# The residual rows spilled during the experts, the eighth expert's gate/up weights in their place

## Chip, cores and metric

One core of a Trainium2 chip runs the whole program. The metric is device time in microseconds (us) of one execution. Times and spans below come from the median of three runs and from one profiled execution.

## What is computed

Two blocks over 512 tokens of width 1024, in float32. The first is attention, pooling and an MLP. The second ends in a mixture of experts, and that is the part that matters here:

```python
x = x + gate_m * hybrid_mixer(h, ...)                  # the residual rows, X
h = rmsnorm(x, norm_ffn) * (1.0 + scale_f) + shift_f
x = x + gate_f * hierarchical_moe(h, ...)              # 32 experts, 2 per token
return rmsnorm(x, norm_final)

for e in range(N_EXPERTS):
    hid = silu(tok @ w_gate[e]) * (tok @ w_up[e])
    out = out + combine[:, e:e + 1] * (hid @ w_down[e])
```

Each token picks two of 32 experts; each expert has gate, up (1024 x 256 each) and down (256 x 1024) weights, 3 MB in all, so that nearly 100 MB of weights are read for 512 tokens.

## The kernel before, in words

**Weights and slots.** An expert's weights are three units of 1 MB: parts 0 and 1 are gate/up (the first and the second half of the 1024 input rows), part 2 is down. I write 7.2 for part 2 of expert 7. A slot of SBUF holds one expert (E_UNIT = 3 x 2048 floats per partition), and there are RING = 7 slots: two in the arena (traces call them `arena`), five in `experts`. Expert b lives in slot `place(b) % 7`, so expert 7 follows expert 0 in slot 0.

**The order of the transfers** is the program order of one engine, SP, that issues all weights. Before the experts it works through a list written out by hand: `expert_part(b, part, signal)` (line 580) issues one unit of the first seven experts, and waits between the calls (lines 586 to 650) hold each unit back until what lay in its place is dead. The part of the list that the change touches is lines 639 to 649: 2.1 and 3.0 once the output projection is done (`unit_done`), 3.2 and 4.1 once the router's logits are done and the h2 rows have landed in memory (`logits`, `hd_out`), and 5.1, 4.2, 5.0 once the rows of block 0 have been gathered (`xg_in[0]`). From expert 7 on `expert_weights(b)` (line 601) issues a whole expert: parts 0 and 1 after gate_up of the slot's last owner (`unit_done`, line 610), part 2 after its down (`m_down`, line 615). A wait of SP holds back every later issue.

**Before the experts.** X holds the residual rows, [128, 4 chunks, 1024]. The second half of each chunk is added by VectorE (`added`, line 1386; `wo2_add` counts 5 to 8 then). TensorE transposes X for the router (line 2291), ScalarE squares and scales it into H2 (line 963, `h2_d`) and stores H2 to memory (line 965, on ACT's DMA queue, `hd_out`). VectorE turns the logits into indices (`idx_d`), and GpSimd (POOL), after waiting for `hd_out` (line 1769) and `idx_d`, gathers the rows of each block of 64 slots from the stored H2 by indirect DMA (line 1776). X is not touched again until the end.

**A block** b is one expert on up to 64 tokens: TensorE transposes the gathered rows (line 2346), VectorE scales and shifts them into XT (`x_copy`, lines 1543 and 1545, each on the whole 128x512), TensorE does gate_up (line 2358, 32 matmuls), ScalarE and VectorE form the hidden values, TensorE does down of the block before (line 2376), VectorE weights the result (line 1560) and POOL scatters it to `y` in memory (line 1780). One more block for overflowing tokens runs ahead of block 16.

**The end.** SP loads `y` in four chunks (line 668) once the scatters up to block 29 have landed. POOL adds a part to X (line 1826), blocks 30 and 31 are placed by matmuls (line 2447), VectorE adds X (line 1621), and after the last norm four chunks are stored.

Of the kernel before, what the change touches and what calls it, by code (L numbers as in the profile page):

```python
# [12 lines left out]
F32 = mybir.dt.float32  # L13
# [5 lines left out]
ALU = mybir.AluOpType  # L19
AX = mybir.AxisListType  # L20

P = 128
S = 512
D = 1024
NC = S // P
KD = D // P
EPS = 1e-6
UNIT = 2048
# [22 lines left out]
RING = 7  # L51
# [27 lines left out]
HALF = D // 2  # L79
# [3 lines left out]
def build(nc, t):  # L83

    ctx = ExitStack()
    with ctx:
# [3 lines left out]
        def sem(name):  # L90
            return ctx.enter_context(nc.semaphore(name))
# [17 lines left out]
        X = sb("x", [P, NC, D])  # L109
# [8 lines left out]
        PS = ctx.enter_context(nc.psum_tensor("ps", [P, 8, 512], F32))  # L118

        def ar(off, n, rows=P):  # L120
            return AR[0:rows, off:off + n]
# [62 lines left out]
        RD = SS[:, 0:8]  # L184
        GMB = ar(17408, 1024)

        GH = ar(12288, 512)
        ROUTE = ar(12800, 280)
        IDXG, IDXS = ar(13080, 52).bitcast(U32), ar(13132, 52).bitcast(U32)
# [40 lines left out]
        SLOTS = [ar(0, E_UNIT), ar(E_UNIT, E_UNIT)] + [EXP[:, x, :] for x in range(RING - 2)]  # L230
# [201 lines left out]
        hn_sq, hn_mm, hn_rt, hn_d, hn_hi, hn_lo = [sem("head_" + x) for x in ("sq", "mean", "root", "gated", "hi", "lo")]  # L432
        gm_in, wo2_chunk, wo2_t, wo2_add = sem("gm_in"), sem("wo2_chunk"), sem("wo2_t"), sem("wo2_add")
        moe_in, wr, logits = [sem(x) for x in ("moe_in", "router_weights", "logits")]
        xr_tr, xr_a, xr_d, h2_d = [sem(x) for x in ("router_x_transposed", "router_x_first", "router_x_last", "h2_scaled")]
        rt_arg, rt_exp = sem("route_arg"), sem("route_exp")
        route_mm, jb_d, route_d, idx_d = [sem("route_" + x) for x in ("mm", "onehots", "experts", "idx")]
# [5 lines left out]
        gu_in = [sem(f"gate_up_in{x}") for x in range(RING - 2)] + loaded  # L443
# [87 lines left out]
        def _(sp):  # L531
# [48 lines left out]
            def expert_part(b, part, signal):  # L580
                w = slice(UNIT * part, UNIT * part + UNIT)
                sp.dma_start(SLOTS[b][:, w], t["w_exp"][b, :, w]).then_inc(signal[b], 16)
# [18 lines left out]
            def expert_weights(b):  # L601
                slot, e = place(b) % RING, t["w_exp"][b, :, :]
                before = place(b) - RING
                if before == OVER_AT:
                    sp.wait_ge(over_step, STEPS * n + 10)
                    before = None
                elif before > OVER_AT:
                    before -= 1
                if b >= RING and before is not None:
                    sp.wait_ge(unit_done, M0 + before + 1)  # L610
                for part in range(2):
                    w = slice(UNIT * part, UNIT * part + UNIT)
                    sp.dma_start(SLOTS[slot][:, w], e[:, w]).then_inc(gu_in[slot], 16)  # L613
                if b >= RING and before is not None:
                    sp.wait_ge(m_down, before + 1)
                sp.dma_start(SLOTS[slot][:, 2 * UNIT:], e[:, 2 * UNIT:]).then_inc(dn_in[slot], 16)
# [19 lines left out]
            expert_part(2, 2, dn_in)  # L636
            expert_part(3, 1, gu_in)
            expert_part(4, 0, gu_in)
            sp.wait_ge(unit_done, M0)
            expert_part(2, 1, gu_in)  # L640
            expert_part(3, 0, gu_in)
            sp.wait_ge(logits, NC)
            sp.wait_ge(hd_out, 16 * NC)
            expert_part(3, 2, dn_in)
            expert_part(4, 1, gu_in)
            sp.wait_ge(xg_in[0], 16)
            expert_part(5, 1, gu_in)
            expert_part(4, 2, dn_in)
            expert_part(5, 0, gu_in)
            for b in range(RING, OVER_AT):  # L650
                expert_weights(b)
            sp.wait_ge(route_d, 1)
# [8 lines left out]
            sp.dma_start(SEL[1], t["tokens"]).then_inc(moe_in, 16)  # L661
            for b in range(OVER_AT, N_EXP):
                expert_weights(b)
            sp.wait_ge(over_y, 16 * n + 16)
            sp.wait_ge(y_out[0], 16 * (N_EXP // 2 - 1))
            sp.wait_ge(y_out[1], 16 * (N_EXP // 2 - 1))
# [352 lines left out]
        def _(dve):  # L1019
# [519 lines left out]
            def x_copy(b, x):  # L1539

                dve.wait_ge(xt_tr, b + 1)
                xt = XT[:, x, :].rearrange("p (c h t) -> p c h t", c=4, h=2)
                dve.tensor_tensor(xt, PS[:, 2 + x, :].rearrange("p (c h t) -> p c h t", c=4, h=2), spread[1], ALU.mult).then_inc(xt_cp, 1)
                dve.wait_ge(xt_cp, 2 * b + 1)
                dve.tensor_tensor(xt, xt, spread[0], ALU.add).then_inc(xt_cp, 1)
# [90 lines left out]
        def _(pool):  # L1636
# [71 lines left out]
            for j in range(3):  # L1708
# [8 lines left out]
                n = J0 + 3 + j  # L1717
# [104 lines left out]
            for b in range(N_EXP - 4, N_EXP - 2):  # L1822
                store(b)
            for c in range(NC):
                pool.wait_ge(chunk_in[c], 32)
                pool.tensor_tensor(X[:, c, :], X[:, c, :], YC[:, c, 0, :], ALU.add).then_inc(chunk_in[c], 1)

        @block.tensor
        def _(pe):
# [520 lines left out]

            def gate_up(b, slot, x, bank, count):

                pe.wait_ge(xt_cp, 2 * b + 2)
                pe.wait_ge(gu_in[slot], count)
                for k in range(KD):
                    h, c = k // 4, k % 4
                    for g in range(2):
                        last = pe.matmul(PS[BLOCK * g:BLOCK * g + BLOCK, bank, 0:256], XT[:, x, P * c + BLOCK * h:P * c + BLOCK * h + BLOCK],  # L2358
                                         SLOTS[slot][:, HALF * k + 256 * g:HALF * k + 256 * g + 256], start=k == 0, stop=k == KD - 1)
                last.then_inc(unit_done, 1)  # L2360

            def h_tr(b, count):
# [302 lines left out]
```

## Time and profile before

| | |
|---|---|
| median of 3 runs | 1348.65 us (1348.15 to 1349.63) |
| the profiled execution | 1349.31 us, of which the span of the trace is 1347.4 us |
| TensorE (PE) busy | 95% of the span |
| VectorE, ScalarE, GpSimd busy | 48%, 29%, 21% |
| moved | 253.41 MB, mean 188 GB/s |
| weights of the experts, SP's queue | 69 + 30 units of 1024 KB, median 22.3 and 20.4 us from issue to landing |

All times of the trace count from the start of the span. A queue's share is the mean busy share of the core's 16 DMA engines. "Landing" is when the transfer's semaphore arrives. An idle engine costs nothing where another sets the end, so the busy shares of this table do not tell which one does.

### The profile page before, as it was taken

The page shows a single profiled execution, that of the slowest core. Times are in us where ns is not written, and L with a number is a line of the kernel's source. Part 1 is how long each engine was busy: PE and PEld are TensorE (multiplying, and loading weights), DVE is VectorE, ACT ScalarE, POOL GpSimd, SP SyncE. Part 2 cuts the span into 40 slices and gives each one's busy share as a digit, 9 for nine tenths or more (in the row PEclk, how much of TensorE's full clock was granted, in tenths as well). Part 3 has the DMA queues.
Part 4 walks back from the last instruction along what each step waited for, and adds up shares of the span by engine and source line. Part 5 has one row for each costly group of instructions (what it writes and reads, how often), then busy time and mean ns, then how long its engine had stood idle before and what let it go on. Part 6 is the DMA issues. An engine that isn't in the chain of part 4 may idle for free.

```text
span 1347.4 us, 17637 instructions
## 1 busy us (share of the span) xinstructions
PE 1279.5 (95%) x7322; PEld 983.3 (73%) x7322; DVE 648.6 (48%) x789; ACT 385.8 (29%) x504; POOL 277.8 (21%) x258
## 2 busy tenths in 40 slices
PE   6999999999999999999999999999989969979986
PEld 5888878877878888888887888777877845534443
DVE  3322633356466365474576722227772446434434
ACT  4222445543242132231325432223322300000003
POOL 1420000003022031130212000173343023323313
PEclk9999999999999999999998999999999979989989
DMA  6522332443425446254351223224005989999996
GB/s 248 195 94 93 110 134 102 146 182 124 158 72 214 152 172 234 93 208 166 125 199 65 91 94 98 90 94 142 2 33 166 365 308 416 417 417 416 418 419 252
DMA packets 45426, 253.41 MB, mean 188 GB/s; under 512 B 9056, under 2 KB 9712, under 8 KB 18220
## 3 DMA queue, kind: packets, MB, share of 16 engines
q1 hardware_dynamic: 36380, 227.99, 44.8%
q0 software_dynamic: 7024, 17.07, 3.4%
q10 hardware_dynamic: 1952, 7.34, 1.4%
q8 instruction: 53, 0.87, 0.3%
q14 instruction: 17, 0.14, 0.0%
HBM read 240.57 MB, written 20.99 MB: 194 GB/s over the span
## 4 chain that ended last, share of the span: by engine, by line
PE 83%; DMA 5%; DVE 5%; issue 3%; ACT 2%; POOL 1%; SPq 1%; POOLq 0%; DVEq 0%; ACTq 0%
PE ps L361 22%; PE ps L363 21%; PE ps L362 21%; PE ps L2358 6%; PE ps L2376 3%; DMA experts<-in_w_exp 2%; PE ps L2193 1%; PE ps L2346 1%; DVE experts L1356 1%; DMA arena<-h,arena 1%; SPq L613 1%; DMA y<-arena 1%; DMA arena<-y 1%; PE ps L1902 1%; DMA ident<-in_ident 0%
## 5 line engine op out<-in xcount | busy, mean ns | idle before, releaser
L346 DVE TENSOR_TENSOR w_low<-raw,w_high 128x2048 fp32r<-128x2048 f32 x81 | 214.4, 2647 | 263.1 <-ACT w_high L342 263.1
L361 PE MATMUL ps<-u_high,w_high 128*128 128x512 f32 (+1 forms) x712 | 279.2, 392 | 1.5 <-DVE u_low L329 1.5
L363 PE MATMUL ps<-u_high,w_low 128*128 128x512 f32 (+1 forms) x712 | 277.4, 390 | 0.0
L362 PE MATMUL ps<-u_low,w_high 128*128 128x512 f32 (+1 forms) x712 | 277.4, 390 | 0.0
L342 ACT ACTIVATE w_high<-raw 128x2048 fp32r<-128x2048 f32 x81 | 154.8, 1911 | 161.1 <-PE ps L363 132.6
L361 PEld LDWEIGHTS ps<-u_high,w_high 128*128 128x128 f32 (+1 forms) x712 | 133.0, 187 | 32.1 <-issue 3.6
L363 PEld LDWEIGHTS ps<-u_high,w_low 128*128 128x128 f32 (+1 forms) x712 | 133.0, 187 | 28.8
L362 PEld LDWEIGHTS ps<-u_low,w_high 128*128 128x128 f32 (+1 forms) x712 | 133.0, 187 | 28.2 <-issue 0.2
L361 PE MATMUL ps<-w_high,v_high 128*128 128x512 f32 x320 | 125.4, 392 | 2.8 <-POOL v_low L1740 2.8
L363 PE MATMUL ps<-w_high,v_low 128*128 128x512 f32 x320 | 124.7, 390 | 0.0
L362 PE MATMUL ps<-w_low,v_high 128*128 128x512 f32 x320 | 124.6, 390 | 0.0
L1694 POOL TENSOR_TENSOR v_low<-arena,v_high 128x1024 fp32r<-128x1024 f32 x16 | 54.0, 3375 | 260.6 <-ACT v_high L813 260.6
L2358 PE MATMUL ps<-experts,arena 128*64 128x256 f32 x704 | 82.5, 388 | 6.4 <-DMA experts<-in_w_exp 5.5
L2358 PEld LDWEIGHTS ps<-experts,arena 128*64 128x64 f32 x704 | 51.8, 139 | 30.7 <-issue 6.1
L361 PE MATMUL ps<-w_high,u_high 128*128 128x512 f32 (+1 forms) x192 | 72.4, 377 | 1.3 <-DVE u_low L1138 1.2
L987 ACT ACTIVATE arena<-ps 128x128 f32<-128x128 f32 x32 | 8.9, 277 | 221.3 <-PE ps L2358 221.3
L363 PE MATMUL ps<-w_high,u_low 128*128 128x512 f32 (+1 forms) x192 | 71.7, 374 | 0.0
L362 PE MATMUL ps<-w_low,u_high 128*128 128x512 f32 (+1 forms) x192 | 71.6, 373 | 0.0
L361 PEld LDWEIGHTS ps<-w_high,v_high 128*128 128x128 f32 x320 | 60.1, 188 | 15.8 <-issue 3.5
L363 PEld LDWEIGHTS ps<-w_high,v_low 128*128 128x128 f32 x320 | 60.1, 188 | 12.6
L362 PEld LDWEIGHTS ps<-w_low,v_high 128*128 128x128 f32 x320 | 60.1, 188 | 12.1
L1550 DVE TENSOR_TENSOR arena<-arena,ps 128x128 f32<-128x128 f32 x32 | 9.2, 287 | 112.0 <-ACT arena L987 112.0
(403 smaller groups left out, 1724.5 us busy)
## 6 DMA issues: line engine op xcount, KB each, us to landing
raw<-in_w SPq DMA_DIRECT2D x82, 1024.0 KB, 5.0
experts<-in_w_exp SPq DMA_DIRECT2D x69, 1024.0 KB, 22.3
arena<-in_w_exp SPq DMA_DIRECT2D x30, 1024.0 KB, 20.4
arena<-in_w_ada SPq DMA_DIRECT2D x24, 1024.0 KB, 4.9
y<-experts ACTq DMA_DIRECT2D x4, 1024.0 KB, 4.8
gates<-arena POOLq DMA_DIRECT2D x16, 256.0 KB, 2.3
arena<-gates POOLq DMA_DIRECT2D x2, 2048.0 KB, 9.5
arena<-y SPq DMA_DIRECT2D x4, 1024.0 KB, 7.8
```

Source lines behind the costliest of these rows:

```text
L342: act.activation(WH[:, 1 - s, :], RAW[:, 1 - s, :], ACT.Copy).then_inc(hi_ready, 1)
L346: dve.tensor_tensor(WL[:, 1 - s, :], RAW[:, 1 - s, :], WH[:, 1 - s, :].bitcast(F32), ALU.subtract).then_inc(lo_ready, 1)
L361: pe.matmul(out, a[0], b[0], start=start, stop=False)
L362: pe.matmul(out, a[0], b[1], start=False, stop=False)
L363: return pe.matmul(out, a[1], b[0], start=False, stop=stop)
L613: sp.dma_start(SLOTS[slot][:, w], e[:, w]).then_inc(gu_in[slot], 16)
L1356: dve.copy_predicated(dst, own, src).then_inc(lvl_a, 1)
L1694: pool.tensor_tensor(VL[:, 2 * s:2 * s + 2, :], SQ[:, s % 2, :, :], VH[:, 2 * s:2 * s + 2, :].bitcast(F32), ALU.subtract).then_inc(hid_lo, 1)
L1902: last = pe.matmul(PS[64 * hh:64 * hh + 64, 4 + pair % 2, P * c:P * c + P], VT[:, kc, 64 * hd:64 * hd + 64], PTB[:, n % 2, x, :], start=(b ...
L2193: last = pe.matmul(out[:, hh, P * c:P * c + P], k_[r, P * c:P * c + P], q_[r, P * c:P * c + P], start=True, stop=True)
L2358: last = pe.matmul(PS[BLOCK * g:BLOCK * g + BLOCK, bank, 0:256], XT[:, x, P * c + BLOCK * h:P * c + BLOCK * h + BLOCK], SLOTS[slot][:, HAL ...
L2376: last = pe.matmul(PS[BLOCK * g:BLOCK * g + BLOCK, 5 + x, :], HT[:, x, BLOCK * k:BLOCK * k + BLOCK], SLOTS[slot][:, w:w + HALF], start=k = ...
```

## The change

X is written to a new tensor `x_mid` in memory, chunk by chunk, after the residual is complete (SP, on the queue of the weights), and read back behind the last expert's weights. In between its 2 MB hold parts 0 and 1 of expert 7 (`NEXT`), which SP issues at the end of the list of the first experts instead of in `expert_weights(7)`; part 2 of expert 7 is issued as before. `gate_up(7)` reads NEXT. Parts 3.2 and 4.1 are issued when the fourth chunk of H2 has been scaled, ahead of the wait for the h2 rows. And `x_copy` of block 0 works in two halves, with gate_up(0) starting on the first.

```diff
+        NEXT = X[:, :, :].rearrange("p c n -> p (c n)")
...
+        x_moves, x_base = gm_in, 16
...
-                if b >= RING and before is not None:
+                if b > RING and before is not None:
                     sp.wait_ge(unit_done, M0 + before + 1)
-                for part in range(2):
+                for part in range(2 * (b != RING)):
...
             expert_part(4, 0, gu_in)
+            for c in range(NC - 1):
+                sp.wait_ge(wo2_add, 5 + c)
+                sp.dma_start(t["x_mid"][P * c:P * c + P, :], X[:, c, :]).then_inc(x_moves, 16)
             sp.wait_ge(unit_done, M0)
             expert_part(2, 1, gu_in)
+            sp.wait_ge(wo2_add, 4 + NC)
+            sp.dma_start(t["x_mid"][P * (NC - 1):S, :], X[:, NC - 1, :]).then_inc(x_moves, 16)
             expert_part(3, 0, gu_in)
+            sp.wait_ge(h2_d, NC)
+            expert_part(3, 2, dn_in)
+            expert_part(4, 1, gu_in)
             sp.wait_ge(logits, NC)
             sp.wait_ge(hd_out, 16 * NC)
-            expert_part(3, 2, dn_in)
-            expert_part(4, 1, gu_in)
             sp.wait_ge(xg_in[0], 16)
             expert_part(5, 1, gu_in)
             expert_part(4, 2, dn_in)
             expert_part(5, 0, gu_in)
+            sp.wait_ge(x_moves, x_base + 16 * NC)
+            sp.wait_ge(xr_tr, NC)
+            for part in range(2):
+                w = slice(UNIT * part, UNIT * part + UNIT)
+                sp.dma_start(NEXT[:, w], t["w_exp"][RING, :, w]).then_inc(x_moves, 16)
...
             for b in range(OVER_AT, N_EXP):
                 expert_weights(b)
+            for c in range(NC):
+                sp.dma_start(X[:, c, :], t["x_mid"][P * c:P * c + P, :]).then_inc(x_moves, 16)
...
+                if b == 0:
+                    for h in range(2):
+                        link(dve.tensor_tensor(xt[:, :, h, :], PS[:, 2 + x, :].rearrange("p (c h t) -> p c h t", c=4, h=2)[:, :, h, :], spread[1][:, :, h, :], ALU.mult))
+                        dve.tensor_tensor(xt[:, :, h, :], xt[:, :, h, :], spread[0][:, :, h, :], ALU.add).then_inc(xt_cp, 1)
+                    return
...
             for c in range(NC):
+                pool.wait_ge(x_moves, x_base + 32 * NC + 32)
                 pool.wait_ge(chunk_in[c], 32)
...
-                pe.wait_ge(xt_cp, 2 * b + 2)
-                pe.wait_ge(gu_in[slot], count)
+                pe.wait_ge(xt_cp, 2 * b + 2 if b else 1)
+                if b == RING:
+                    pe.wait_ge(x_moves, x_base + 16 * NC + 32)
+                else:
+                    pe.wait_ge(gu_in[slot], count - 32 * (slot == 0 and b > RING))
+                weights = NEXT if b == RING else SLOTS[slot]
                 for k in range(KD):
                     h, c = k // 4, k % 4
+                    if b == 0 and k == 4:
+                        pe.wait_ge(xt_cp, 2)
```

## Rows read from the trace of the kernel before

**Rows 1.** Page, slices: GB/s moved in each of 40 equal slices of the span.

```profile
GB/s 248 195 94 93 110 134 102 146 182 124 158 72 214 152 172 234 93 208 166 125 199 65 91 94 98 90 94 142 2 33 166 365 308 416 417 417 416 418 419 252
```

**Rows 2.** Chain that ended last, 1260 to 1348: start us, us, what.

```profile
1283.30 29.76 DMA experts<-in_w_exp
...
1313.19 3.67 PE ps L2358 x32
...
1321.51 2.43 DMA y<-arena
...
1324.02 0.33 SPq L668
```

**Rows 3.** Waits of PE, 1090 to 1347: total us, times, longest us.

```profile
PE ps L2358 <- DMA experts<-in_w_exp: 5.5, 4, 2.4
```

**Rows 4.** Busy us by stretch; last: PE clock, DMA share, GB/s.

```profile
1067.00:1068.00 1.00, 1.00 (x8) 0.91 (x8) 0.00 (x0) 1.00 (x3) 0.60 (x2) 1.00 0.08 33
...
1081.00:1082.00 1.00, 0.03 (x2) 0.00 (x0) 0.86 (x3) 0.01 (x1) 0.00 (x0) 0.50 0.13 49
...
1105.00:1106.00 1.00, 1.00 (x8) 0.26 (x4) 0.96 (x2) 0.00 (x0) 0.00 (x0) 1.00 0.00 0
...
1108.00:1313.00 205.00, 189.19 (x1327) 99.58 (x1323) 90.41 (x208) 8.04 (x29) 61.08 (x64) 0.97 1.02 416
...
1318.00:1319.00 1.00, 1.00 (x8) 0.15 (x4) 0.97 (x2) 0.00 (x0) 0.00 (x0) 1.00 0.57 229
...
1322.00:1323.00 1.00, 1.00 (x12) 0.83 (x10) 0.00 (x0) 0.00 (x0) 0.48 (x1) 1.00 0.04 16
```

**Rows 5.** Timeline of SP: start us, us, line, DMA, how many.

```profile
1082.26 0.80 SPq L582 DMA_DIRECT2D experts<-in_w_exp  x2
...
1098.00 0.80 SPq L613 DMA_DIRECT2D arena<-in_w_exp  x2
1106.47 0.33 SPq L616 DMA_DIRECT2D arena<-in_w_exp  x1
...
1293.98 2.16 SPq L616 DMA_DIRECT2D experts<-in_w_exp  x1
```

**Rows 6.** DMA view, 1090 to 1106.4, then 1106.5 to 1323: packets, MB, share.

```profile
q1 hardware_dynamic: 720, 5.24, 82.2%
...
q1 hardware_dynamic: 11088, 79.96, 89.3%
```

**Rows 7.** Timelines of DVE and ACT before the experts.

```profile
1071.11 0.69 DVE L1386 TENSOR_TENSOR x<-x,arena 128x512 f32<-128x512 f32 x1
...
1076.69 0.33 ACTq L965 DMA_DIRECT2D h<-experts  x1
```

**Rows 8.** Chain that ended last, 1052 to 1110.

```profile
1084.63 0.04 POOLq L1776
...
1085.48 4.36 DMA arena<-h,arena
...
1091.11 0.70 DVE arena L1543
...
1092.58 5.40 PE ps L2358 x32
```

**Rows 9.** Us to landing: issues at 1068.3, 1076.69; gathers; issues at 1293.98, 1324.02.

```profile
h<-experts ACTq DMA_DIRECT2D x1, 512.0 KB, 2.6
...
h<-experts ACTq DMA_DIRECT2D x1, 512.0 KB, 5.5
...
DMA to landing us min/median/max: 2.5/7.0/8.4
...
experts<-in_w_exp SPq DMA_DIRECT2D x1, 1024.0 KB, 29.2
...
arena<-y SPq DMA_DIRECT2D x1, 1024.0 KB, 4.7
```

**Rows 10.** All 32 scatters (line 1780), us to landing.

```profile
DMA to landing us min/median/max: 2.4/6.7/7.7
```

**Rows 11.** Timeline of DVE: a 128x256 operation that reads PSUM.

```profile
1081.07 0.42 DVE L1471 TENSOR_TENSOR arena<-arena,ps 128x256 f32<-128x256 f32 x1
```

More of the change, by code:

```diff
@@ L2351, in gate_up @@
             def gate_up(b, slot, x, bank, count):
-                pe.wait_ge(xt_cp, 2 * b + 2)
-                pe.wait_ge(gu_in[slot], count)
+                pe.wait_ge(xt_cp, 2 * b + 2 if b else 1)
[4 more added lines that the diff above has]
+                weights = NEXT if b == RING else SLOTS[slot]
                 for k in range(KD):
                     h, c = k // 4, k % 4
+                    if b == 0 and k == 4:
+                        pe.wait_ge(xt_cp, 2)
                     for g in range(2):
                         last = pe.matmul(PS[BLOCK * g:BLOCK * g + BLOCK, bank, 0:256], XT[:, x, P * c + BLOCK * h:P * c + BLOCK * h + BLOCK],
-                                         SLOTS[slot][:, HALF * k + 256 * g:HALF * k + 256 * g + 256], start=k == 0, stop=k == KD - 1)
+                                         weights[:, HALF * k + 256 * g:HALF * k + 256 * g + 256], start=k == 0, stop=k == KD - 1)
                 last.then_inc(unit_done, 1)
@@ L2658 @@
     aps["gates"] = nc.dram_tensor("gates", [2, P, 8, S], F32, kind="Internal").ap()
+    aps["x_mid"] = nc.dram_tensor("x_mid", [S, D], F32, kind="Internal").ap()
     aps["h2"] = nc.dram_tensor("h2", [S, D], F32, kind="Internal").ap()
```

## The prediction

> **What bounds the kernel now.** I began with the page's slices: the last quarter of the span moves 416 to 419 GB/s without a pause [rows 1], the experts' stage. The chain of waits says what that traffic holds up at the end: the second gate/up unit of expert 30 is 29.76 us under way, lands at 1313.06 and releases the matmuls at 1313.19; then come down(29), the scatter of its rows (2.43 us), the loads of y, and the finish [rows 2]. The list of waits agrees: the gate/up matmuls wait 5.5 us on weights in the `experts` slots alone [rows 3]. So the end hangs on the transfers, not on TensorE.
>
> Next question: since when do the transfers run without a hole? The busy times by stretch show a share of 1.02 from 1108 to 1313, but 0.00 at 1105 to 1106, 0.13 at 1081 to 1082 and 0.08 at 1067 to 1068 [rows 4]. SP's timeline explains the last hole: 7.0 and 7.1 (gate/up of expert 7; I write expert.part) are issued at 1098.00 and are through before 1105; 7.2 goes out at 1106.47, because line 615 waits for down(0), and 8.0 and 8.1 stand behind it in program order [rows 5]. I call that moment t0. At t0 the queue is **empty**. Everything that SP issues after it, 79.96 MB, runs back to back until the end [rows 4, 6]. Hence: time = t0 + (bytes issued behind t0) / 417 GB/s + tail.
>
> **The change, part by part.**
>
> *Expert 7's gate/up moved ahead of t0.* One would hope for 2 x 1.05 MB / 417 GB/s = 5.0 us. But 7.0 and 7.1 already lie ahead of t0. Between 1090 and 1106.4 the queue carries 5.24 MB, five units: 5.1, 4.2, 5.0, then 7.0 and 7.1 [rows 6]. After the change the same five are in that stretch, two of them into X. SP then stands at the same wait for down(0), 7.2 first, 8.0 behind. Bytes behind t0 are unchanged, the hole ahead of it merely grows. Worth **0.0** in itself. The new wait of gate_up(7) costs nothing: the units are issued at about 1091 and needed some 45 us later. Ends: 0 to -5.0; I take 0, since the empty queue at 1105 excludes that earlier bytes shorten what follows.
>
> *Spill of X (2.1 MB, 5.0 us of DMA).* Chunks 0 to 2 go out as soon as their residual is added, behind weights that run until about 1066; the fourth is complete at 1071.8 [rows 7]. SP idles there, so four issues at about 0.4 us cost nothing. 3.0, behind the fourth's wait, leaves 1.5 us later and is wanted 40 us later: nothing. The 5.0 us fill the hole at 1067 (about 2.6 us wide) and push back the rest.
>
> *3.2 and 4.1 earlier.* Before, they leave at 1082.26 [rows 5], when the h2 rows have landed; now at h2_d = 4, about 1076.7. That closes the hole at 1081 (about 2.8 us to 1083.8). Two holes closed are 5.4 us, one spill added 5.0: the backlog ends at 1089.2 - 0.4, less perhaps 0.6 for the slow starts beside the first hole, so at **1088.2**, one us sooner. Who minds? The gather of block 0's rows: issued 1085.48, 4.36 us, while an undisturbed one takes 2.5 [rows 8, 9]; it ended as 4.1 ended. I take -0.9; ends -1.9 (undisturbed) and, below, +2.7.
>
> *Who is late next: the h2 rows.* POOL waits for hd_out and for the indices; the indices came last, at 1084.63 [rows 8]. The fourth store is issued at 1076.69 and takes 5.5 us against 2.6 for the first [rows 7, 9]: 1.3 us of the surplus is the third store ahead of it in its own queue (0.52 MB), the rest waiting beside 2.1 and 3.0. Now about 1 MB of older units and 2.1 MB of 3.2 and 4.1 stand beside it. Ends: 1082.2 as before, or after all of the backlog, 1088.2 + 1.0 = 1089.2. I take the middle, 1085.7: one us behind the indices. That costs little, for the gather then ends in the quiet after 1088.2: 1085.7 + 0.8 + 2.5 = 1089.0, the same -0.9. The Trainium skill (DMA: Bandwidth & Descriptors, "Queues, rings and completion order") says that each DMA engine takes turns between queues, packet by packet. By it the store, whose rows are 4 KB against the weights' 8 KB, would get a third of the bytes and land near 1085.6; the sum would stay, and the upper end could not occur.
>
> *First x copy in halves.* Now 0.70 + 0.70 us between the transposes and gate_up(0), the first of them at 1091.11 [rows 8]. A 128x256 operation takes 0.42 [rows 11], so the first half is ready after about 0.84 with its link: **-0.6**. The second half is done 0.9 us later, and the first 16 matmuls take half of 5.40, 2.7 us: hidden. Everything up to down(0) is one chain on TensorE, so it all reaches t0. Ends -0.3 to -0.7.
>
> *t0 moves* by -0.9 - 0.6 = **-1.5** us, and the whole stretch with it.
>
> *Reload of X (2.1 MB) behind the last unit.* On average the engines are free early: share 0.57 at 1318. But 0.04 is left at 1322, one straggling engine [rows 4], and 31.2 lands only at 1293.98 + 29.2 = 1323.2 [rows 5, 9]. The reload is behind it on each engine: 2.1 MB at 417 GB/s is 5.0 us, so the straggler is through at 1328.2. Chunk 0 of y landed at 1324.02 + 4.7 = 1328.7, having started 2.5 us before, at 1326.2 [rows 2, 9]. On the straggler it now starts 2.0 us later, and the other chunks follow it at 2.5 us each: **+2.0**. The scatter shares engines with the reload too; under full load its kind needs 6.7 against 2.4 [rows 10], but here only the last part of the reload is beside it, so it takes perhaps 1 us, hidden under these 2.0. Ends: 0 (all engines even) to +4.3 (scatter as under full load). The four issues are free, SP idles until 1324. POOL's new wait for X is over before y lands.
>
> *The rest.* A few more semaphore tests on POOL, SP and TensorE, hundredths of a us each (the MOVE of POOL's queue at 1084.63 took 0.04 [rows 8]), most of them beside work. gate_up(0) takes 5.40 us against 3.67 for a late one [rows 2, 8]; I let that whole stretch move with the chain and price no change in it.
>
> **Sum:** -1.5 + 2.0 = +0.5 us. The profiled execution took 1349.31 us (span 1347.4), 0.66 above the median 1348.65; the shift is applied to the median: **1349.1**.
>
> **Rivals.** What a measurement can tell from no change is about 0.2%, 2.7 us.
> - *Slower: the h2 rows are starved.* Place: hd_out at line 1769. If the ACT queue gets next to nothing beside a full SP queue, the stores land at 1089.2, the gather ends at 1089.2 + 0.8 + 2.5 = 1092.5, 2.7 late. 2.7 - 0.6 + 2.0 = +4.1: **1352.8**. It decides against my case once hd_out lands after about 1087.5. For it: 5.5 against 2.6 with little left beside it. Against: 1.3 of the 2.9 us are the third store, so the weights cost it little over 1.5. 0.18.
> - *The hoped-for gain.* If something I misread lets work issued after t0 start in the hole, up to 5.0 us come on top: **1344.1**. Against it stands the 0.00 at 1105. 0.10.
> - *The tail is hidden.* The stragglers are even this time, or the reload runs on engines that are free: no 2.0. **1347.1**, and 1346.1 with an undisturbed gather. 0.17, a third of it beyond the 0.2%.
> - *It doesn't do what it says*: X isn't free in time and gate_up(7) stalls. The spills end by 1077, the units are asked for 14 us later. 0.01.
> - My case: 0.54.
>
> **How the numbers follow.** Faster: 0.10 + 0.05 + 0.02 from my own spread = 0.17. Slower: 0.18 + 0.01 = 0.19. Within 0.2%: 0.64. The range runs from a part of the hoped-for gain, 1345.2, to the starved rows, 1352.8.
>
> **What would show it.** Right: the share of DMA is 0.00 again for over 2 us just before 7.2 is issued; that issue at about 1105.0; from it to the end of gate/up(30) as long as before, 206.6 us; gather(0) near 3.4 us; gate_up(0) 0.9 us after its transposes instead of 1.5; chunk 0 of y some 6.7 us after its issue instead of 4.7, with 31.2 and the reload visible until about 1327. Wrong: that stretch of 206.6 us shorter by several us would make the hoped-for gain true; gather(0) issued after 1087 would mean starved rows; chunk 0 of y in 4.7 us, a hidden tail.

## The result and the profile after

| | before | after |
|---|---|---|
| median of 14 runs each | 1348.66 us | 1353.10 us |
| ratio | | 1.0034, 95% interval 1.0026 to 1.0041 |
| span of the profiled execution | 1347.4 us | 1352.0 us |

The change makes the kernel slower by 0.34%, 4.4 us, clear of the 0.2% that a measurement can tell. The most likely case of the prediction (+0.5 us, no difference) was wrong; of its rivals the one on the slower side, the starved h2 rows, gave 1352.8.

The profile of after, chain that ended last (start us, us, what), first around the start of the experts:

```profile
1075.18 10.80 DMA h<-experts
...
1086.85 2.96 DMA arena<-h,arena
...
1091.08 0.43 DVE arena L1560
...
1092.01 6.60 PE ps L2385 x32
...
1107.07 0.26 PE ps L2392
```

The fourth h2 store, 5.5 us before [rows 9], takes 10.80, and the chain now runs through it: before, the indices released the gather [rows 8]. The gather itself is quick, 2.96 instead of 4.36. gate_up(0) starts 1.04 us after its transposes instead of 1.58, but lasts 6.60 instead of 5.40.

SP's timeline of after, with 7.2 at 1107.11 and the reload behind 31.2:

```profile
1107.11 0.33 SPq L618 DMA_DIRECT2D arena<-in_w_exp  x1
...
1295.78 2.17 SPq L618 DMA_DIRECT2D experts<-in_w_exp  x1
1297.99 9.64 SPq L678 DMA_DIRECT2D x<-x_mid  x4
1327.73 2.06 SPq L683 DMA_DIRECT2D arena<-y  x4
```

Busy times by stretch of after (the last three columns: granted clock, DMA share, GB/s):

```profile
1067.00:1068.00 1.00, 1.00 (x7) 0.80 (x6) 0.00 (x0) 0.82 (x1) 0.00 (x0) 1.00 1.00 410
...
1106.00:1107.00 1.00, 1.00 (x6) 0.14 (x3) 0.88 (x2) 0.00 (x0) 0.00 (x0) 1.00 0.00 0
1108.00:1313.00 205.00, 188.44 (x1333) 98.64 (x1329) 90.49 (x209) 8.03 (x29) 61.73 (x64) 0.98 1.02 416
1322.00:1323.00 1.00, 1.00 (x14) 0.79 (x12) 0.00 (x0) 0.00 (x0) 0.81 (x1) 1.00 0.86 352
1326.00:1327.00 1.00, 1.00 (x6) 0.26 (x3) 0.20 (x2) 0.90 (x2) 0.00 (x0) 1.00 0.27 107
1334.00:1335.00 1.00, 1.00 (x4) 0.20 (x2) 0.00 (x0) 0.00 (x0) 0.98 (x1) 0.50 1.01 426
```

Against [rows 4]: the hole at 1067 is full (share 1.00), the share before t0 is 0.00 as before, the saturated stretch runs at the same 416 GB/s, and at 1322, where 0.04 was left, the reload keeps 0.86 busy. TensorE's granted clock is 0.50 in the finish at 1334, the lower of its two levels, where it was 1.00 in the kernel before.

The end of after, chain:

```profile
1313.52 3.67 PE ps L2385 x32
...
1321.84 5.81 DMA y<-arena
...
1327.73 4.76 DMA arena<-y
...
1333.69 2.08 PE ps L2474 x4
```

The scatter beside the reload takes 5.81 us instead of 2.43 [rows 2].

**Where the 4.6 us of span are.** I cut both profiles at the same events: R, the start of VectorE's addition to the last half chunk of X (1071.11 before [rows 7], 1069.59 after); the issue of 7.2 (t0); the start of gate_up(30); the end. R itself falls between 1067.8 and 1071.3 in the eighteen profiles of this case, at 1067.80 and 1071.26 in two of one and the same kernel, so the -1.52 there is a difference of executions.

| piece | before | after | difference |
|---|---|---|---|
| start to R | 1071.11 | 1069.59 | -1.52 |
| R to the gather's start | 14.37 | 17.26 | +2.89 |
| gather's start to the transposes | 4.40 | 3.01 | -1.39 |
| transposes to gate_up(0) | 2.70 | 2.15 | -0.55 |
| gate_up(0) to the issue of 7.2 | 13.89 | 15.10 | +1.21 |
| 7.2 to gate_up(30) | 206.72 | 206.41 | -0.31 |
| gate_up(30) to the scatter's landing | 10.75 | 14.13 | +3.38 |
| from there to the end | 23.46 | 24.35 | +0.89 |

In this pair of profiles t0 is 2.2 us late and the tail 4.3 us longer. The stretch between is unmoved, although two units were taken out of the list that feeds it. How far one pair can be trusted for t0 is a question of its own, below.

### The profile page after: what moved, and what is told of

It is laid out like the page before. It is cut to its first block, busy times and chain, and to the rows that moved or that the text cites. A ratio compares the mean times of both kernels' runs of the same rounds, so it can differ in the third digit from the quotient of the medians.

```text
span 1352.0 us, 17652 instructions
## 1 busy us (share of the span) xinstructions
PE 1278.2 (95%) x7322; PEld 980.1 (72%) x7322; DVE 648.5 (48%) x791; ACT 385.9 (29%) x504; POOL 278.4 (21%) x258
## 4 chain that ended last, share of the span: by engine, by line
PE 81%; DMA 8%; DVE 5%; issue 2%; ACT 2%; POOL 1%; SPq 0%; POOLq 0%; ACTq 0%; DVEq 0%
PE ps L362 21%; PE ps L364 21%; PE ps L363 21%; PE ps L2385 6%; DMA experts<-in_w_exp 4%; PE ps L2403 2%; PE ps L2214 1%; DVE experts L1371 1%; DMA y<-arena 1%; PE ps L2367 1%; DMA h<-experts 1%; DMA arena<-h,arena 1%; PE ps L1923 1%; DMA ident<-in_ident 1%; PE ps L1910 0%
```

## The experiments

Each kernel was timed against the kernel before on the same chip, five to fourteen executions of it; the ratio is the safer number, since the median of the kernel before was itself 1348.5 to 1349.4 us beside them. A profile shows one execution: those of late_units, no_reload, swap_before and swap_after took 1.6, 2.7, 2.9 and 2.9 us more than the median of their kernel, the longest of it in each case. "R to t0", "stretch" (7.2 to gate_up(30)) and "tail" (gate_up(30) to the end) are cut from its profile as in the table above.

| run | median us | ratio, 95% | R to t0 | stretch | tail |
|---|---|---|---|---|---|
| before | 1348.66 | 1 | 35.36 | 206.72 | 34.21 |
| after | 1353.10 | 1.0034 (1.0026 to 1.0041) | 37.52 | 206.41 | 38.48 |
| late_units | 1357.22 | 1.0052 (1.0038 to 1.0066) | 39.38 | 206.53 | 40.09 |
| spill_only | 1351.89 | 1.0020 (1.0012 to 1.0029) | 39.46 | 206.31 | 34.46 |
| early_units | 1348.63 | 0.9996 (0.9987 to 1.0005) | 35.38 | 206.44 | 34.41 |
| split_only | 1348.04 | 0.9993 (0.9984 to 1.0002) | 35.54 | 206.49 | 34.35 |
| next_only | 1347.61 | 0.9991 (0.9982 to 1.0000) | 34.90 | 206.48 | 34.53 |
| no_reload | 1349.24 | 1.0003 (0.9994 to 1.0012) | 37.77 | 206.53 | 34.44 |
| early_reload | 1354.48 | 1.0040 (1.0027 to 1.0053) | 35.71 | 211.52 | 34.39 |

The timed runs alone already share out the loss: without both moves of X the changed kernel is at 0.9991, with the spill at 1.0003, with spill and reload at 1.0034. The reload costs 0.31%, 4.2 us, with an interval of about 0.12% to either side. The spill costs 0.12%, 1.6 us, by these kernels, and the rest of the change earns about 1.2 us; both of these are as large as their intervals and may be nothing.

### 3.2 and 4.1 back behind the h2 rows

```diff
-            sp.wait_ge(h2_d, NC)
-            expert_part(3, 2, dn_in)
-            expert_part(4, 1, gu_in)
             sp.wait_ge(logits, NC)
             sp.wait_ge(hd_out, 16 * NC)
+            expert_part(3, 2, dn_in)
+            expert_part(4, 1, gu_in)
```

> The changed kernel with 3.2 and 4.1 back behind the wait for the landed h2 rows; spill, expert 7 in X, reload and halved copy stay. Theory (the h2 stores starve behind SP's full queue, mostly behind 3.2 and 4.1): the fourth h2 store takes about 6 us instead of 10.8, the first gather is issued when the indices are ready (about 14.3 us after the last out-projection matmul ends, instead of 17.2), t0 comes 1.5 to 3 us sooner than in the changed kernel, the tail stays as it is: 1350.5 to 1351.8 us. Rival (the spilled 2 MB starve the stores, not the two units): the store still takes 9 us or more and the time stays within 0.5 us of 1353.1.

Measured: 1357.22 us, ratio 1.0052 against 1.0034, slower than the change it was to mend. Both theories fell: the store takes 8.79 us, not 6, close to the rival's 9, so the spill delays it too; but the time did not stay, as the rival had it. Chain of late_units:

```profile
1076.38 8.79 DMA h<-experts
...
1086.05 7.08 DMA arena<-h,arena
```

The gather is issued 2 us sooner after R than in the changed kernel, but 3.2 and 4.1 now leave in the moment before it and it takes 7.08 us. In the kernel before they had left 3.2 us ahead of the gather (1082.26 against 1085.48), and it took 4.36. Beside the spill, moving the two units forward is worth 1.9 us at t0 in this pair of profiles; by these profiles it is not what costs. The tail of 40.09 holds a scatter of 5.9 us, as in the changed kernel, and a longer time at half clock.

### The spill alone

```diff
             expert_part(4, 0, gu_in)
+            for c in range(NC - 1):
+                sp.wait_ge(wo2_add, 5 + c)
+                sp.dma_start(t["x_mid"][P * c:P * c + P, :], X[:, c, :]).then_inc(x_moves, 16)
             sp.wait_ge(unit_done, M0)
             expert_part(2, 1, gu_in)
+            sp.wait_ge(wo2_add, 4 + NC)
+            sp.dma_start(t["x_mid"][P * (NC - 1):S, :], X[:, NC - 1, :]).then_inc(x_moves, 16)
...
```

> The kernel before plus the four writes of X to memory on SP's queue, and nothing else of the change: X is not overwritten and not read back, expert 7 has its usual slot, 3.2 and 4.1 wait for the landed h2 rows. Theory (2 MB more in SP's queue ahead of 2.1 and 3.0 starve the h2 stores, which moves 3.2 and 4.1 beside the first gather): fourth store 8.5 to 9 us instead of 5.5, first gather about 7 us instead of 4.4, 7.2 issued 3.5 to 4 us later after the last residual add than before (39 instead of 35.4), tail as before: 1352 to 1353 us. Rival (the write fills idle DMA time and is free): 1349 us.

Measured: 1351.89 us. Chain of spill_only:

```profile
1076.26 8.76 DMA h<-experts
...
1085.89 6.96 DMA arena<-h,arena
```

The theory's parts hold: store 8.76, gather 6.96, t0 4.1 us later, tail unchanged. The median lies 0.1 us below the range expected, and the ratio gives 2.7 us. A write of 2 MB into holes of the DMA is not free here: it lengthens the queue beside the stores, and by that moves 3.2 and 4.1 beside the gather, and the chain waits for both.

### 3.2 and 4.1 early alone

```diff
+            sp.wait_ge(h2_d, NC)
+            expert_part(3, 2, dn_in)
+            expert_part(4, 1, gu_in)
             sp.wait_ge(logits, NC)
             sp.wait_ge(hd_out, 16 * NC)
-            expert_part(3, 2, dn_in)
-            expert_part(4, 1, gu_in)
```

> The kernel before with only one edit: 3.2 and 4.1 issued at the fourth scaled row, ahead of the wait for the landed h2 rows. No spill. Theory (any full SP queue beside the stores starves them): the fourth store takes 7 to 9 us, so it lands near or behind the indices; the first gather is then issued 0 to 1.5 us later but runs undisturbed in 2.5 to 3 us: time 1348.0 to 1349.5. Rival (only the spill makes the queue long enough): the store takes 6 us at most, the gather is issued as before and ends 1.5 us sooner: 1347.2 us.

Measured: 1348.63 us. Chain of early_units:

```profile
1075.36 8.27 DMA h<-experts
...
1084.50 3.03 DMA arena<-h,arena
```

The time lies in the theory's range, the store in it too. The store goes from 5.5 to 8.27 us, the gather from 4.36 to 3.03. The chain now names the store as what released the gather: it lands 13.86 us after R, 0.3 us behind the 13.5 at which the indices came before. So spill and early units each add about 3 us to the store, and both together 5.3 (10.80). The store had about 2.4 us of room before the indices: the early units use it up, the spill on top overruns it by 2.5 us more.

### The halved first copy alone

```diff
                 xt = XT[:, x, :].rearrange("p (c h t) -> p c h t", c=4, h=2)
+                if b == 0:
+                    for h in range(2):
+                        link(dve.tensor_tensor(... ALU.mult))
+                        dve.tensor_tensor(... ALU.add).then_inc(xt_cp, 1)
+                    return
...
-                pe.wait_ge(xt_cp, 2 * b + 2)
+                pe.wait_ge(xt_cp, 2 * b + 2 if b else 1)
...
+                    if b == 0 and k == 4:
+                        pe.wait_ge(xt_cp, 2)
```

> The kernel before with the halved first x copy alone. Both theories: gate_up(0) starts 0.5 us sooner after its transposes. If t0 sets the end: 0.4 to 0.7 us off the time, 1348.0 to 1348.3. If the lower clock in gate_up(0) eats it: no change, 1348.7, with gate_up(0) itself taking longer than 5.4 us.

Measured: 1348.04 us, in the range of the first theory, but the ratio is 0.9993 with an interval that holds 1, so the times do not decide between the two. gate_up(0) starts 0.54 us sooner after its transposes, and takes longer. PE's timeline of split_only, then of early_units:

```profile
1090.58 5.96 PE L2365 MATMUL ps<-arena 128*64 128x256 f32 x32 [1.04 <-DVE arena L1546]
```

```profile
1090.27 6.36 PE L2359 MATMUL ps<-arena 128*64 128x256 f32 x32 [1.58 <-DVE arena L1546]
```

Cut from R, gate_up(0) starts at 21.47 before, 21.06 in split_only, 20.50 in early_units, and ends at 26.85, 27.02 and 26.86. In these profiles the earlier start is given back: the granted clock stays at 0.50 for the first 3.5 us of gate_up(0) before, for 4.7 in split_only and 5.5 in early_units, so more of the 32 matmuls run at the lower of the two clock levels. The further profiles below show that this length varies by as much without any edit.

### Expert 7 in X, without moving X

```diff
-            for c in range(NC - 1):
-                sp.wait_ge(wo2_add, 5 + c)
-                sp.dma_start(t["x_mid"][P * c:P * c + P, :], X[:, c, :]).then_inc(x_moves, 16)
...
-            for c in range(NC):
-                sp.dma_start(X[:, c, :], t["x_mid"][P * c:P * c + P, :]).then_inc(x_moves, 16)
```

> The changed kernel without both moves of X: it leaves out saving and restoring the residual rows (the final sum adds what lies in X), and keeps expert 7's gate/up units in X, 3.2 and 4.1 early, and the halved copy. Theory (the eighth expert's place is worth 0.0, since SP stands empty-handed at the wait for down(0)): a hole of 2 us or more in the DMA share just before 7.2 is issued, 206.5 us from that issue to the start of gate_up(30), fourth h2 store about 8 us, 1347.5 to 1348.9 us. Rival (the hoped-for gain is there and the moves of X hide it): about 5 us off, 1343.5 us, with the 206.5 us shortened.

Measured: 1347.61 us, ratio 0.9991. This is what the idea itself earns, with the moves of X, its cost, left out. Busy times by stretch of next_only; 7.2 is issued at 1104.39:

```profile
1103.00:1104.00 1.00, 1.00 (x8) 0.18 (x4) 0.96 (x2) 0.00 (x0) 0.00 (x0) 1.00 0.08 18
1104.00:1105.00 1.00, 1.00 (x7) 0.48 (x7) 0.79 (x2) 0.00 (x0) 0.00 (x0) 1.00 0.01 2
```

The hole is there, the stretch is 206.48 us. The 5 us hoped for are not: the second theory is excluded. A gain of 1.2 us is left by the ratio, of which the profile shows 0.5 at t0 (34.90 against 35.36, by the quicker gather and the halved copy), and the interval reaches to none at all.

### The reload left out, and the reload moved

```diff
-            for c in range(NC):
-                sp.dma_start(X[:, c, :], t["x_mid"][P * c:P * c + P, :]).then_inc(x_moves, 16)
...
```

> The changed kernel without reading X back: it leaves out the restoring of the residual rows, so that the final sum adds what lies in X. Theory (the reload stands beside the last scatter and delays it, and TensorE's clock falls in the longer wait): the last scatter is back at 2.4 us, the first chunk of y at 4.7, and the distance from the start of gate_up(30) to the end of the span is 34.2 us as before the change instead of 38.5: 1348.5 to 1349.3 us. Rival from the prediction (the reload only delays y on straggling DMA engines): scatter unchanged at 5.8 us and only 2.0 us gained, 1351.1 us.

Measured: 1349.24 us, tail 34.44, and the scatter as before the change. Chain of no_reload:

```profile
1323.88 2.58 DMA y<-arena
```

The theory holds; the prediction's mechanism (the reload delays y by 2.0 us on a straggling DMA engine) does not, for the scatter is back at 2.6 us, and with it came the whole 4.0 us of tail. One thing does not fit at first: t0 is as late as in the changed kernel (37.77), yet the timed runs are level with the kernel before. The profiled execution took 1351.95 us, the longest of the eleven, against a median of 1349.24, so its t0 is not the typical one. The other way to get it back is to pay for the bytes elsewhere:

```diff
             for b in range(RING, OVER_AT):
                 expert_weights(b)
+                if b == RING + 7:
+                    for c in range(NC):
+                        sp.dma_start(X[:, c, :], t["x_mid"][P * c:P * c + P, :]).then_inc(x_moves, 16)
...
-            for c in range(NC):
-                sp.dma_start(X[:, c, :], t["x_mid"][P * c:P * c + P, :]).then_inc(x_moves, 16)
```

> The changed kernel with X read back right behind expert 14's weights, inside the full stretch, instead of behind the last expert's. Theory (every byte behind the empty queue adds its time, 2.1 MB / 417 GB/s = 5.0 us; the tail gets its 4.2 us back): 211.5 us from the issue of 7.2 to the start of gate_up(30), scatter 2.5 us, 34.3 us from there to the end; 1353.6 to 1354.3 us. Rival (TensorE's lead hides the 5 us, or the stretch has slack): 206.5 stays, 1349 us.

Measured: 1354.48 us, stretch 211.52, tail 34.39; chain of early_reload:

```profile
1318.51 3.67 PE ps L2386 x32
...
1326.83 2.51 DMA y<-arena
```

Stretch and tail fell on the theory, the median 0.2 us above its range. 2.1 MB put into the full stretch cost 5.0 us, in this profile and by the ratios (1.0040 against 1.0003); at the very end they cost 4.2, and the intervals do not separate the two.

### The hole before 7.2

The hole is not made by a lack of room but by the order of SP's program: down of expert b is issued ahead of gate/up of expert b+1, although TensorE runs gate_up(b+1) ahead of down(b), so that the place of the part issued later is free first.

```diff
+            def in_turn(bs):
+                due = None
+                for b in bs:
+                    down_of_b = expert_weights(b)
+                    if due is not None:
+                        due()
+                    due = down_of_b
+                due()
...
-            for b in range(RING, OVER_AT):
-                expert_weights(b)
+            in_turn(range(RING, OVER_AT))
```

(`expert_weights(b)` issues parts 0 and 1 and returns the issue of part 2.) For experts 7 to 15 alone:

> The kernel before with gate/up of expert b+1 ahead of down of expert b for the experts 7 to 15 alone; from 16 on the old order. Theory (the gain of the reordering has two parts, the hole before 7.2 and the last units): gate_up(30) starts 240 us after the last residual add, 2.1 sooner than before; tail 34.3 us; 1346.5 to 1347.2 us. Rival (all of the gain comes from the order of the last units): 1348.8 us, as before.

Measured: 1346.16 us, 0.3 below the theory's range, ratio 0.9982 (0.9972 to 0.9992); the rival, no gain, is excluded. R to gate_up(30) is 239.86 us against 242.08, the tail 34.31. SP's timeline and the busy times of swap_first:

```profile
1104.60 1.32 SPq L613 DMA_DIRECT2D arena<-in_w_exp  x2
1107.05 0.33 SPq L619 DMA_DIRECT2D arena<-in_w_exp  x1
```

```profile
1105.00:1106.00 1.00, 1.00 (x8) 0.36 (x8) 0.97 (x3) 0.00 (x0) 0.00 (x0) 1.00 0.98 201
1106.00:1107.00 1.00, 1.00 (x7) 0.19 (x3) 0.82 (x2) 0.00 (x0) 0.00 (x0) 1.00 0.66 229
```

8.0 leaves 2.4 us ahead of 7.2, and where the share was 0.00 before, it is now 0.98 and 0.66. With the new order for all experts, on the kernel before:

> The kernel before with one edit: in the experts' stream SP issues gate/up of expert b+1 ahead of down of expert b, which is the order in which TensorE frees the slots and asks for the units. Theory (the hole before 7.2 comes from the wait for down(0), and the end hangs on gate/up(30)): 8.0 and 8.1 go out when gate_up(1) ends, 2.4 us sooner, so the hole of 2.2 us nearly closes; and gate/up(30) lands one unit, 2.5 us, sooner at the end, with 29.2 behind it just in time; together 4 to 5 us: 1344 to 1345 us. Rival (the end hangs on the straggling last unit 31.2, whose place in the order does not change): only the hole's 2.1 us, 1346.6 us.

Measured: 1346.10 us, ratio 0.9974 (0.9965 to 0.9983), which is the rival's gain of the hole alone (1346.6) and half a us; the theory's 4 to 5 us did not come. R to gate_up(30) is 238.51, 3.6 us less than before, but the tail grew from 34.2 to 39.1: a unit earlier, the last scatter lies beside the last weights and takes 4.67 us, TensorE waits for y, and its clock falls. The gain past that of swap_first is within the intervals. On the changed kernel:

> The changed kernel with the same edit: gate/up of expert b+1 issued ahead of down of expert b. Theory: the hole of 3.5 us shrinks by the 2.4 us between gate_up(1) and down(0), the last scatter starts 2.5 to 3 us sooner, but then lies wholly beside the reload, which still has to pass: 1349.5 to 1351 us, 4 to 6 us behind the kernel before with this edit. Rival (with the order mended, the eighth place pays off): as fast as the kernel before with this edit or faster.

Measured: 1351.34 us, ratio 1.0010 (1.0001 to 1.0019), 5.2 us behind the same order without the change; R to gate_up(30) 239.62, tail 41.56. The median lies 0.3 us above the range expected, the sign and the distance to swap_before are the theory's; the eighth place does not pay with the mended order either.

### TensorE kept busy in the finish, and all of it together

```diff
             pe.wait_ge(y_cp, N_EXP - 1)
+            for again in range(4):
+                for h in range(2):
+                    pe.matmul(PS[:, SUM_BANK[2] + h, :]...., start=True, stop=True)
             fresh(2)
```

> The kernel before with the mended order for all experts, plus eight matmuls of ones ahead of the third clearing of the sum's banks, into banks that are cleared right after, while TensorE would wait 2.4 us for y. Theory (the wait lets the granted clock fall to half, and the placing of the rows then takes twice as long): clock stays at 1.00 until y is summed, 28 placing matmuls in about 5 us instead of 7.9, distance from gate_up(30) to the end 36 to 37 us instead of 39.1: 1344.0 to 1345.3 us. Rival (the finish is paced by the loads of y and ScalarE, not by TensorE's clock): within 0.5 us of 1346.1.

The kernel is swap_before with these eight matmuls. Measured: 1346.22 us, ratio 0.9978 (0.9969 to 0.9987). PE's timeline, swap_before and then swap_warm:

```profile
1327.28 2.08 PE L2457 MATMUL ps<-arena 64*128 64x512 f32 x4 [2.44 <-ACT ps L1013]
1329.29 1.04 PE L2446 MATMUL ps<-ident 128*128 128x512 bf16 x2
1330.25 7.92 PE L2457 MATMUL ps<-arena 64*128 64x512 f32 x28
```

```profile
1322.59 1.90 PE L2462 MATMUL ps<-ident 128*128 128x512 bf16 x8
...
1327.22 2.85 PE L2457 MATMUL ps<-arena 64*128 64x512 f32 x12
```

In the profile the edit does what was meant: the granted clock stays at 1.00 until 1339.8, where swap_before has 0.50 from 1327 to 1333, and the tail is 36.25 us instead of 39.1. Over twelve runs each, no difference: 1346.22 against 1346.10. The rival's number came out, though I cannot say by its reason. The two profiles are no fair pair: the profiled execution of swap_before took 1349.03 us, 2.9 above the median, that of swap_warm 1344.97, 1.3 below, and in other executions of swap_before the clock may not have fallen.

> The kernel before with the mended order and the eight extra matmuls, and the two parts of the change that cost no DMA time: the halved first x copy, and 3.2 and 4.1 at the fourth scaled row. Theory (these two bring gate_up(0) forward by up to 1 us, as much as the lower clock leaves): 0 to 1 us better than the version without them, 1343.3 to 1345.3 us. Rival (both are eaten whole by the lower clock in gate_up(0)): no difference.

Measured: 1345.44 us, ratio 0.9978 (0.9969 to 0.9987), the lowest median of all, 0.1 us above the theory's range and not to be told from swap_warm: the theory's gain over it is not shown. gate_up(0) starts 1.4 us sooner after R than in swap_warm and ends 0.5 sooner. It is 0.22% faster than the kernel before, and 7.7 us below the changed kernel by the medians.

### How late is t0 really?

The profile of after had t0 2.2 us late, no_reload 2.4, early_reload 0.35 with the same code up to there, and the timed runs of no_reload only 0.03%. So both kernels were profiled twice more, unchanged.

> The changed kernel itself, a further profiled execution. Theory A (the profile's 2.2 us late t0 is typical): the distance from the last residual add to the issue of 7.2 is 37.3 to 37.8 us, gate_up(0) 6.3 to 6.6 us. Theory B (typical is what early_reload showed with the same start, as the timed runs of no_reload and early_reload at only 0.4 us above their byte counts suggest): 35.7 to 36.5 us, gate_up(0) near 5.2 us. Tail 38 to 39 us, scatter 5.8 us by both.

> The changed kernel once more. Theory A: R to t0 37.3 to 37.8 us as in three of four profiles with this start. Theory B: 35.7 to 36.5 us. Scatter 5.8 us, tail 38 to 39 us.

> The kernel before itself, a further profiled execution: 35.4 us from the last residual add to the issue of 7.2 by both theories, with a spread of 0.3 us if gate_up(0)'s length (5.4 us) is the code's, of 0.7 us or more if it is the execution's; tail 34.2 to 34.5 us.

> The kernel before once more: as the other look at it, 35.4 us to t0 and a tail of 34.2 to 34.5 us; the last residual add starts near 1069.5 or near 1071 us, by the execution.

PE's timeline, gate_up(0), of after_look1, after_look2 and before_look2:

```profile
1093.44 5.20 PE L2385 MATMUL ps<-arena 128*64 128x256 f32 x32 [1.05 <-DVE arena L1561]
```

```profile
1089.89 5.54 PE L2385 MATMUL ps<-arena 128*64 128x256 f32 x32 [1.05 <-DVE arena L1561]
```

```profile
1091.91 6.23 PE L2358 MATMUL ps<-arena 128*64 128x256 f32 x32 [1.58 <-DVE arena L1545]
```

| | R to gather | R to gate_up(0) | gate_up(0) | R to t0 | tail |
|---|---|---|---|---|---|
| before | 14.37 | 21.47 | 5.38 | 35.36 | 34.21 |
| before_look1 | 14.39 | 22.51 | 5.37 | 36.40 | 34.19 |
| before_look2 | 15.54 | 21.38 | 6.23 | 36.13 | 34.31 |
| after | 17.26 | 22.42 | 6.58 | 37.52 | 38.48 |
| after_look1 | 17.02 | 22.18 | 5.20 | 35.90 | 38.72 |
| after_look2 | 16.94 | 22.09 | 5.54 | 36.16 | 39.82 |

The two new profiles of the changed kernel agree with theory B (the first in every number, the second with a gate_up(0) of 5.54 and a tail of 39.82 instead of 38 to 39), but with the older ones both cases occur: of the six profiles with this start three have t0 at 35.7 to 36.2 us and three at 37.5 to 37.8, and two of those three, no_reload and swap_after, took 2.7 and 2.9 us more than the median of their kernel. The kernel before scatters by 1.0 us where 0.3 had been allowed, and only in before_look2 by the length of gate_up(0); in before_look1 the gather took 5.4 us instead of 4.4. The late gather is in the code (16.9 to 17.3 in all six profiles with this start). The length of gate_up(0) is the execution's: 5.4 to 6.2 us in the kernel before, 5.2 to 6.6 in the changed one.

Over six profiles with the old start (before, before_look1, before_look2, swap_first, swap_before, swap_warm) R to t0 is 35.8 us on average, over the six with the new one (after, after_look1, after_look2, no_reload, early_reload, swap_after) 36.8: about **1.0 us** later, give or take 0.9. The timed runs of no_reload, whose stretch and tail are those of before, say 0.4 us, between -0.8 and +1.6. So the change makes t0 later by 0 to 2 us; that it brings t0 forward by 1.5 us is excluded by both.

The tail is not a matter of chance: the scatter takes 5.8 us in all three profiles of the changed kernel and 2.4 to 2.5 in all three of before. What follows it, 23.4 to 23.5 us before, is 24.4, 24.6 and 25.7 in the changed kernel, by how long the clock stays at half.

## Why the prediction was wrong

**What bounds the kernel: right.** Time = t0 + bytes behind t0 + tail. In the twelve profiles whose kernels leave those bytes and their order alone, the stretch is 206.3 to 207.0 us; with 2.1 MB more it is 211.52, as expected to 0.1 us. The bytes have to be those of all queues, though: the 79.96 MB that the prediction names are SP's alone and would take 192 us at 417 GB/s; the gathers and scatters on GpSimd's queue bring another 7.5 MB, and 85.5 MB in all moved in the 206.6 us.

**Expert 7's units moved ahead, worth 0.0: right**, shown by next_only (share 0.01 just before 7.2, stretch 206.48) and by the unchanged stretch of after. The hoped-for gain (0.10) did not exist.

**The tail: right in place, half in size, wrong in mechanism. The first step that failed.** +2.0 was taken for y behind the reload on a straggling DMA engine, and the scatter's delay was set at 1 us, hidden under it. The scatter took 5.81, +3.4, close to the 6.7 of a full load [rows 10], which the text held for the upper end; y then took its usual 4.76 from there. The reload was visible until 1327, as forecast, and the scatter landed at 1327.7, when the last of it was through. The scatter's 80 packets, which all pass between 1323 and 1324 in the kernel before, come in after as 30, 17, 8, 22 and 3 in the five microseconds from 1323, between 203 packets of SP's queue. If the 16 engines share the 80 evenly, 5 each, the 25 of the last two microseconds belong to several engines, not to one straggler; which engines, and what held them, was not measured. On top came 0.9 us in which the placing of the rows ran at half clock, after TensorE had waited 3.4 us for y; that the wait lets the clock fall is what swap_warm's clock supports, and its time does not show. That the reload causes the whole is shown by no_reload: without it all goes, 4.2 us in the timed runs.

**The h2 rows: the second step that failed.** The text put their landing between 1082.2 and 1089.2 and took the middle, 1085.7; in after it comes 16.39 us after R, which is 1087.5 in the times of before, the point from which the rival was said to decide. By the rule of the Trainium skill that the prediction quotes (DMA: Bandwidth & Descriptors, "Queues, rings and completion order"), queues take turns packet by packet, and the estimate worked out from it was 1085.6, 8.9 us after the issue, where 10.8 were measured. The queue view of after, 1076.9 to 1084.5, with the stores' queue as q10 and SP's as q1, agrees with the rule itself:

```profile
q1 hardware_dynamic: 299, 2.16, 67.4%
q10 hardware_dynamic: 280, 1.04, 33.4%
```

The two queues move about as many packets, and the stores, third and fourth together, get a third of the bytes: 7.6 us for both. The other 3.2 of the 10.80 us lie at the ends: 1.7 from the issue of the fourth to the first packet of that stretch, and 1.5 from its last to the landing. What makes these ends long no run here shows. So the rival's picture, next to nothing for the stores, does not hold either; the step was mis-sized: of the 8.9 us of the estimate, 7.6 for the bytes leave 1.3 for the ends, which took 3.2. The gather then ran in the quiet, as the text said (2.96 us), but the rows reached TensorE's transposes 1.2 us late on average over six profiles against six (20.2 us after R against 19.1), where I had them 0.9 early: 2.1 us of the miss, or somewhat less if the timed runs are right about t0.

**The halved copy: right in its place,** 0.55 us at the start of gate_up(0), and not to be seen in the time. The text priced no change in gate_up(0)'s 5.40 us; they turn out to be 5.1 to 6.6 by the execution, more than the halves move.

**The sum.** Predicted -1.5 at t0 and +2.0 in the tail; found about +0.4 (timed runs) to +1.0 (profiles) and +4.2 to +4.8. Against the measured 4.4 this is a little too much, which the scatter of t0 covers.

**The rivals.** The starved rows (1352.8, 0.18) came closest, 0.3 below the median, but for half a wrong reason: it had +2.1 at the start and +2.0 in the tail, where there is at most about 1.0 and over 4. The hoped-for gain and the hidden tail did not happen. The range ended at 1352.8, since its upper end joined the worst start with the middle tail and left the tail's own upper end, +4.3, out. The measured tail lies at that end.

## What to carry to other kernels

Before pricing more prefetch room, find the moment at which the transfer queue is last empty, and ask what SP waits for there: room that is filled ahead of that moment moves nothing. Here the wait stood in the wrong order, and issuing gate/up of the next expert ahead of down of this one gained 0.2 to 0.3%, where the eighth place gained nothing. Bulk transfers put into idle DMA time are charged to the short transfers that a chain waits for, and here they had to be costed at or near the duration under full load, not at the middle. Bytes at the end of the program were hardly cheaper: 2.1 MB cost 4.2 us behind the last weights and 5.0 inside the stream.

## What I had not expected of the hardware

- A 0.52 MB store on ACT's queue took 2.6 us alone, 5.5 to 6.5 behind another of its kind and beside what was left of 2.1 and 3.0, 8.3 to 9.0 with 2 MB more in SP's queue (five kernels), 10.4 to 10.8 with 4 MB more (four).
- Two queues with work took turns packet by packet: 280 packets of 4 KB rows beside 299 of mostly 8 KB rows in 7.6 us of the changed kernel.
- gate_up(0), 32 matmuls after a time at half clock, takes 5.1 to 6.6 us with the same code. In the ten profiles without the spill it starts 20.4 to 22.5 us after R and ends 26.4 to 27.9 after it; by a straight line through the ten, the end moves by 0.55 us for each us of the start, so about half of an earlier start is lost. What sets the moment at which the granted clock rises stays open.
- Parts that no edit touches scatter by up to 3.5 us between executions (R at 1067.8 to 1071.3), which hides a difference of 4 us between two spans; cut at shared events, differences of over 1 to 2 us can be read from one pair of profiles, smaller ones not.
